# Routed experts: a dense dispatch table, one GpSimd loop over pairs of blocks, and two output buffers

**Profile.** One profiled execution on the slowest core, in us unless ns is written; L12 is line 12 of the kernel. 1 busy time (PEld: TensorE's weight loads), 2 busy tenths in 40 slices (PEclk: granted clock), 3 DMA queues, 4 the chain that ended last, 5 costly groups with the idle time before them and its releaser, 6 DMA issues.

```text
span 2725.8 us, 31532 instructions
## 1 busy us (share of the span) xinstructions
PE 2318.4 (85%) x9706; PEld 1555.0 (57%) x9707; DVE 1465.6 (54%) x2086; ACT 944.8 (35%) x1289; POOL 710.7 (26%) x812
## 2 busy tenths in 40 slices
PE   7989999888778878899875889898998888899891
PEld 2544444665656656344632667676776666676671
DVE  2079999755656434112631566546445554545645
ACT  2141022211111133002212565446545554545542
POOL 0000000111112100000065444443444443444443
PEclk8999999778778879999886999999999998999996
DMA  7010000000000010621704898879778787878964
GB/s 237 1 62 31 31 31 0 1 1 1 1 1 1 1 62 1 223 110 31 274 24 155 268 319 291 268 213 333 231 232 267 241 274 212 277 236 242 312 162 146
DMA packets 99744, 395.39 MB, mean 145 GB/s; under 512 B 13411, under 2 KB 19678, under 8 KB 75102
## 3 DMA queue, kind: packets, MB, share of 16 engines
q1 hardware_dynamic: 65886, 279.09, 26.4%
q0 software_dynamic: 32640, 111.24, 18.2%
q10 hardware_dynamic: 1152, 4.19, 0.4%
HBM read 321.01 MB, written 73.47 MB: 145 GB/s over the span
## 4 chain that ended last, share of the span: by engine, by line
PE 46%; DMA 26%; POOL 11%; DVE 8%; issue 7%; ACT 2%; POOLq 1%; PEldq 0%; SPq 0%; DVEq 0%; PEld 0%; ACTq 0%
PE psum L875 42%; DMA moe_sum<-arena,idx_out 19%; DMA arena<-xn_tokens,idx_now 4%; POOL idx_hold L562 3%; POOL idx_out L562 3%; POOL dispatch L540 2%; POOL idx_last L562 2%; DMA arena<-in_ada_w_dram 1%; ACT arena L613 1%; PE psum L1240 1%; DVE arena L1484 1%; DVE arena L1474 1%; PE psum L1117 1%; DVE arena L1712 1%; DVE arena L1467 0%
## 5 line engine op out<-in xcount | busy, mean ns | idle before, releaser
L875 PE MATMUL psum<-arena 128*128 128x128 f32 (+6 forms) x3728 | 1037.7, 433 | 73.0 <-ACT arena L613 31.1
L875 PEld LDWEIGHTS psum<-arena 128*128 128x128 f32 (+3 forms) x3728 | 578.1, 198 | 513.9 <-issue 398.4
L613 ACT ACTIVATE arena<-psum 128x512 f32<-128x512 f32 (+4 forms) x367 | 239.8, 654 | 872.7 <-PE psum L875 459.8
L1651 DVE TENSOR_TENSOR wl<-raw,wh 128x2048 fp32r<-128x2048 f32 x96 | 216.5, 2283 | 77.3 <-ACT wh L613 77.3
L1688 DVE SCALAR_TENSOR_TENSOR arena<-arena,psum 128x128 f32<-128x128 f32 x204 | 61.7, 344 | 350.6 <-ACT arena L845 350.6
L1240 PE MATMUL psum<-ident,arena 128*128 128x128 f32 x824 | 150.3, 291 | 89.1 <-DMA arena<-xn_tokens,idx_now 88.9
L875 PE MATMUL psum<-wl,xT_high 128*128 128x512 f32 x816 | 201.9, 389 | 0.0
L576 POOL DMA_INDIRECT moe_sum<-arena,idx_out x105 | 166.8, 1588 | 108.0 <-POOL idx_last L562 54.4
L613 ACT ACTIVATE wh<-raw 128x2048 fp32r<-128x2048 f32 x96 | 180.2, 1915 | 6.0 <-DMA moe_sum<-arena 6.0
L562 POOL TENSOR_TENSOR idx_out<-idx_hold,idx_zero 128x1 int32<-128x1 int32 x105 | 88.0, 838 | 346.4 <-DMA moe_sum<-arena,idx_out 326.4
L1403 DVE MAX8 m<-arena 128x8 f32<-128x384 f32 (+5 forms) x192 | 171.5, 893 | 5.7
(11 more groups left out here) (303 smaller groups left out, 2907.2 us busy)
## 6 DMA issues: line engine op xcount, KB each, us to landing
raw<-in_exp_w_gate_dram SPq DMA_DIRECT2D x64, 1024.0 KB, 7.3
raw<-in_exp_w_up_dram SPq DMA_DIRECT2D x64, 1024.0 KB, 9.5
raw<-in_exp_w_down_dram SPq DMA_DIRECT2D x64, 1024.0 KB, 12.0
arena<-in_ada_w_dram SPq DMA_DIRECT2D x12, 2048.0 KB, 8.4
arena<-in_w_in_dram SPq DMA_DIRECT2D x5, 2048.0 KB, 7.7
arena<-in_x_dram SPq DMA_DIRECT2D x16, 512.0 KB, 12.4
arena<-in_w_out_dram SPq DMA_DIRECT2D x2, 2048.0 KB, 10.6
x_rows<-arena SPq DMA_DIRECT2D x8, 512.0 KB, 13.4
```

The source lines that it names most:

```text
L613: return act.activation(out_, in_, ACT.Copy, **kw)
L875: return pe.matmul(out_, lhsT, rhs, start=first, stop=last)
L1651: return tt(out_, x_, high.bitcast(F32), ALU.subtract)
```

**Old kernel.**

| what | before |
|---|---|
| time, median of 3 | 2735.28 us |
| profiled execution: time / span | 2727.66 / 2725.8 us |
| TensorE busy (whole span) | 2318.4 us, 85% |
| GpSimd busy | 710.7 us, 26% |
| gathers / scatters in the loop | 103 / 105 |
| first scatter to last scatter, start | 1480.6 to 2671.2 us |
| gather, issue to landing, min / median / max | 3.9 / 6.0 / 12.6 us |
| scatter, issue to landing, min / median / max | 6.0 / 7.5 / 11.5 us |

**Computes.**

```python
def moe_ffn(h, router_w, router_b, w_gate, w_up, w_down, s_gate, s_up, s_down):
    ...
    _, top_e = lax.top_k(jnp.where(expert_mask, choice, -jnp.inf), TOP_K)      # 8 of 64 experts
    ...
    counts = jnp.bincount(flat_e, length=N_EXPERTS)
    padded = (counts + MOE_BLOCK - 1) // MOE_BLOCK * MOE_BLOCK                 # blocks of 128 tokens
    ...
    def expert_block(args):
        tok, gt, e = args
        xb = jnp.take(xt, tok, axis=0, mode="fill", fill_value=0)
        hb = jax.nn.silu(xb @ w_gate[e]) * (xb @ w_up[e])
        return (hb @ w_down[e]) * gt[:, None].astype(xb.dtype)
    ...
    routed = jax.ops.segment_sum(y.reshape(cap, D), buf_tok, num_segments=n_tok)
    shared = (jax.nn.silu(xt @ s_gate) * (xt @ s_up)) @ s_down
    return (routed + shared).reshape(B, T, D)
```

**Modification.** The table holds the blocks of all experts one after another (256 columns, the first two and those past the end empty), for which VectorE makes the running sum of the block counts in six doubling steps; two TensorE products made it before. GpSimd no longer loops over experts: it loops over pairs of blocks, gathers first, reads both index columns from the table, and scatters from one of two halves of `ysb` by the parity of the block. ScalarE's copy waits for the scatter two back, not for the last one.

```diff
-        table_dram = nc.dram_tensor("dispatch", (P * NE * CAP, 2), I32).ap()
+        table_dram = nc.dram_tensor("dispatch", (P * COLS, 2), I32).ap()        # COLS = 256
...
-        xg, ysb, zero_rows = at(72, D), at(76, D), at(88, D)
+        xg, ysb, zero_rows = at(72, D), at(132, 2 * D), at(88, D)
...  GpSimd
-            def gather(g):
-                pool.indirect_dma_start(xg, None, xn_dram, bass.IndirectOffsetOnAxis(idx_now[:, 0:1], 0)).then_inc(s_gathered, 16)
...
-            def scatter(g):
-                pool.wait_ge(s_scattered, 16 * g + 16)
-                pool.sem_inc(s_paced, 1)
-                shift(idx_out, idx_hold, 3 * g + 4)
-                shift(idx_hold, idx_last, 3 * g + 5)
-                shift(idx_last, idx_now, 3 * g + 6)
-                pool.wait_ge(s_y_ready, g + 1)
-                pool.sem_inc(s_paced, 1)
-                pool.indirect_dma_start(acc_dram, bass.IndirectOffsetOnAxis(idx_out[:, 0:1], 0), ysb, None,
-                                        compute_op=ALU.add).then_inc(s_scattered, 16)
...
+            def step(pair, i):
+                g = pool.snap(pair * 2 + i)
+                pool.wait_ge(s_xg_read, g + 1)
+                pool.tensor_tensor(idx_now[:, 0:1], tbl[:, bass.ds((pair * 2 + i) * 2 + 4, 1)], idx_zero[:, 0:1],
+                                   ALU.add).then_inc(s_idx_g, 1)
+                pool.wait_ge(s_idx_g, g + 1)
+                pool.sem_inc(s_paced, 1)
                 pool.indirect_dma_start(xg, None, xn_dram, bass.IndirectOffsetOnAxis(idx_now[:, 0:1], 0)).then_inc(s_gathered, 16)
+                pool.wait_ge(s_scattered, g * 16 + 16)
                 pool.sem_inc(s_paced, 1)
+                pool.tensor_tensor(idx_out[i][:, 0:1], tbl[:, bass.ds((pair * 2 + i) * 2, 1)],
+                                   (idx_zero, idx_shift)[i][:, 0:1], ALU.add).then_inc(s_idx_s, 1)
+                pool.wait_ge(s_idx_s, g + 2)
+                pool.wait_ge(s_y_ready, g + 1)
+                pool.sem_inc(s_paced, 1)
+                pool.indirect_dma_start(acc_dram, bass.IndirectOffsetOnAxis(idx_out[i][:, 0:1], 0), ysb[:, i * D:(i + 1) * D], None,
                                         compute_op=ALU.add).then_inc(s_scattered, 16)
...
-            with pool.Fori(0, NE) as e:
-                nb = pool.value_load(ints[0:1, bass.ds(e, 1)], min_val=1, max_val=CAP)
-                b0 = pool.value_load(ints[0:1, bass.ds(e + NE, 1)], min_val=0, max_val=NE * CAP)
-                with pool.Fori(0, nb) as b:
...
+            with pool.Fori(0, pairs) as pair:
+                for i in range(2):
+                    step(pair, i)
...  ScalarE, at the start and in each block
-            act.activation(epsc[:, 2:3], epsc[:, 0:1], ACT.Copy).then_inc(s_y_ready, 2)
+            act.activation(epsc[:, 2:3], epsc[:, 0:1], ACT.Copy).then_inc(s_y_ready, 1)
...
-                    act.wait_ge(s_scattered, 16 * g + 48)
+                    act.wait_ge(s_scattered, 16 * g + 16)
                     act.wait_ge(s_y_full, g + 1)
-                    copy(ysb, bank(5, 2)).then_inc(s_y_ready, 1)
+                    act.sem_inc(s_paced, 1)
+                    copy(ysb[:, bass.ds(((g + 1) & 1) * D, D)], bank(5, 2)).then_inc(s_y_ready, 1)
...  TensorE
-                        pe.wait_ge(s_y_ready, g + 3)
+                        pe.wait_ge(s_y_ready, g + 2)
...  VectorE, ahead of the dispatch lists
+            for n in range(6):
+                dst, far = run[n % 2], 1 << n
+                dve.tensor_copy(dst[:, 0:far], src[:, 0:far])
+                link(tt(dst[:, far:NE], src[:, far:NE], src[:, 0:NE - far], ALU.add))
+                src = dst
```

More of the change, by code:

```diff
@@ L42 @@
 CAP = T // P
+COLS = 256
 NEG, TAKEN, TAKEN_CUT = -1e30, -3e38, -2e38
@@ L179, in build @@
         xp = at(96, NT * D).rearrange("p (t d) -> p t d", t=NT)
-        tbl = at(128, NE * CAP * 2).bitcast(I32)
+        tbl = at(128, COLS * 2).bitcast(I32)
         condrep = at(132, NK * P).rearrange("p (k n) -> p k n", k=NK)
@@ L206, in build @@
         rowc = sb("rowc", [P, 2 * H])
-        ints = sb("ints", [1, 2 * NE + 1], I32)
+        ints = sb("ints", [1, 2 * NE + 2], I32)
         m8 = sb("m8", [P, 8])
@@ L219, in build @@
         nbf = pre[1][:, 192:256]
-        nbc = pre[1][0:NE, 256:384]
-        idx_now, idx_last, idx_hold, idx_out, idx_zero = (sb(n, [P, 1], I32) for n in (
-            "idx_now", "idx_last", "idx_hold", "idx_out", "idx_zero"))
+        run = [pre[1][:, 256 + NE * i:256 + NE * (i + 1)] for i in range(2)]
+        idx_now, idx_out0, idx_out1, idx_zero, idx_shift = (sb(n, [P, 1], I32) for n in (
+            "idx_now", "idx_out0", "idx_out1", "idx_zero", "idx_shift"))
+        idx_out = (idx_out0, idx_out1)
         psum = ctx.enter_context(nc.psum_tensor("psum", [P, 8 * HALF], F32))
@@ L328, in build @@
         s_h2_full, s_h2_act, s_h2_dve, s_rl_full, s_rsc_ready = (sem(n) for n in ("h2_full", "h2_act", "h2_dve", "rl_full", "rsc_ready"))
-        s_mask_ready, s_pos_full, s_nbr_ready, s_nbt_full, s_nbt_ready = (sem(n) for n in ("mask_ready", "pos_full", "nbr_ready", "nbt_full", "nbt_ready"))
+        s_mask_ready, s_pos_full = (sem(n) for n in ("mask_ready", "pos_full"))
         s_lists_ready, s_tbl_init, s_filler_out, s_tbl_in = (sem(n) for n in ("lists_ready", "tbl_init", "filler_out", "tbl_in"))
@@ L440, in _ @@
                 sp.dma_start(x2r[t], x2_dram[TILE(t), :]).then_inc(s_x2_moved, 16)
-            sp.wait_ge(s_small_done, 7)
+            sp.wait_ge(s_small_done, 5)
             for t in range(NT):
@@ L513, in _ @@
                                channel_multiplier=0).then_inc(s_small_done, 1)
-            pool.iota(di[0][:, 0:NE], pattern=[[T, NE]], base=1, channel_multiplier=0).then_inc(s_small_done, 1)
-            pool.wait_ge(s_small_done, 2)
-            pool.tensor_copy(erow[:, :], di[0][:, 0:NE]).then_inc(s_small_done, 1)
             pool.iota(pay.rearrange("p (t k two) -> p t k two", t=NT, two=2)[:, :, :, 0:1],
@@ L519, in _ @@
             tv = tbl.rearrange("p (n two) -> p n two", two=2)
-            pool.iota(tv[:, :, 0:1], pattern=[[0, NE * CAP], [0, 1]], base=T, channel_multiplier=1).then_inc(s_tbl_init, 1)
-            pool.iota(tv[:, :, 1:2], pattern=[[0, NE * CAP], [0, 1]], base=0, channel_multiplier=0).then_inc(s_tbl_init, 1)
+            pool.iota(tv[:, :, 0:1], pattern=[[0, COLS], [0, 1]], base=T, channel_multiplier=1).then_inc(s_tbl_init, 1)
+            pool.iota(tv[:, :, 1:2], pattern=[[0, COLS], [0, 1]], base=0, channel_multiplier=0).then_inc(s_tbl_init, 1)
             pool.wait_ge(s_y1_full, 2 * NT)
@@ L544, in _ @@
             pool.dma_start(tbl, table_dram.rearrange("(p n) two -> p (n two)", p=P)).then_inc(s_tbl_in, 16)
-            for rows in (idx_now, idx_last, idx_hold):
-                pool.iota(rows[:, 0:1], pattern=[[0, 1]], base=T, channel_multiplier=1).then_inc(s_idx_s, 1)
             pool.wait_ge(s_xn_out, 16 * NT)
@@ L549, in _ @@
             pool.iota(idx_zero[:, 0:1], pattern=[[0, 1]], base=0, channel_multiplier=0).then_inc(s_small_done, 1)
-            pool.wait_ge(s_small_done, 6)
-            pool.wait_ge(s_idx_s, 3)
+            pool.iota(idx_shift[:, 0:1], pattern=[[0, 1]], base=0, channel_multiplier=0).then_inc(s_idx_s, 1)
+            pool.wait_ge(s_small_done, 4)
+            pool.wait_ge(s_idx_s, 1)
             pool.wait_ge(s_tbl_in, 16)
@@ L555, in _ @@
             pool.wait_ge(s_cnt_ready, 1)
-            def gather(g):
+            def step(pair, i):
[5 more added lines that the diff above has]
+                pool.sem_inc(s_paced, 1)
                 pool.indirect_dma_start(xg, None, xn_dram, bass.IndirectOffsetOnAxis(idx_now[:, 0:1], 0)).then_inc(s_gathered, 16)
-            def shift(dst, src, done):
-                pool.tensor_tensor(dst[:, 0:1], src[:, 0:1], idx_zero[:, 0:1], ALU.add).then_inc(s_idx_s, 1)
-                pool.wait_ge(s_idx_s, done)
+                pool.wait_ge(s_scattered, g * 16 + 16)
@@ L574, in scatter @@
+                pool.wait_ge(s_idx_s, g + 2)
                 pool.wait_ge(s_y_ready, g + 1)
                 pool.sem_inc(s_paced, 1)
-                pool.indirect_dma_start(acc_dram, bass.IndirectOffsetOnAxis(idx_out[:, 0:1], 0), ysb, None,
+                pool.indirect_dma_start(acc_dram, bass.IndirectOffsetOnAxis(idx_out[i][:, 0:1], 0), ysb[:, i * D:(i + 1) * D], None,
                                         compute_op=ALU.add).then_inc(s_scattered, 16)
-            with pool.Fori(0, NE) as e:
-                nb = pool.value_load(ints[0:1, bass.ds(e, 1)], min_val=1, max_val=CAP)
-                b0 = pool.value_load(ints[0:1, bass.ds(e + NE, 1)], min_val=0, max_val=NE * CAP)
-                with pool.Fori(0, nb) as b:
[L583 to L589, removed]
-                    pool.sem_inc(s_paced, 1)
-                    gather(g)
@@ L593, in _ @@
[L593 to L600, removed]
```

(49 more changed lines are left out.)

**Forecast.** The prediction took GpSimd's serial loop to bound the routed experts. It counted on 70 us of at most 92 us, plus about 7 us for the first gather, less 2 to 4 us for the scan: net about 75 us, 2660 us (2615 to 2705).

**After the run.** New time over old: 0.9924, so faster.

The changed kernel takes 2706.9 us (median of 20 runs, 2685.3 to 2722.05); the kernel before took 2733.16 us in the same comparison (20 runs, 2712.39 to 2759.23). The medians differ by 26 us, a third of the 75 us forecast; the ratio over the compared runs is 0.9924, 95% interval 0.99 to 0.9948, which is some 21 us. The kernel is faster by about 1%, and its time lies just above the range of 2615 to 2705 us.

A forecast was written before the change was run, and what follows sets the result against it.

The forecast's parts named there:

- 75 us forecast: Whole kernel: the net saving predicted from the routed experts, the first gather and the longer scan, about 75 us.
- GpSimd's serial loop: Routed experts: scatter waits and gathers queued behind scatters were said to hold blocks at 11.4 us, against TensorE's own 10.5.
- 102 blocks times 0.9 us is 92 us at most: Routed experts: upper limit of the saving if every block ran at TensorE's own pace, 92 us.
- The 70 us term: Routed experts: the part of the 92 us limit counted on, since busier DMA engines would take the rest.
- The first gather comes 7 us sooner: Ahead of the expert loop: the first gather no longer stands behind a scatter and three copies, about 7 us saved.
- The scan of the block counts gives back 2 to 4 us: Ahead of the dispatch lists: VectorE's longer scan was estimated to cost 2 to 4 us.
- The DMA engines take some of the gain: Routed experts: the same bytes in less time push DMA toward 338 GB/s and 11.0 us blocks, a deduction of 22 us.
- The way to the other side: Routed experts: DMA engines, not GpSimd, hold blocks at 11.4 us or more; the longer scan remains: 2745 us; chance of slower 0.06.
- ScalarE gets two scatters' time through the second buffer: Routed experts: each ScalarE output copy gets two scatters' time; part of the 70 us, no size of its own.

**Why the prediction was wrong.**

Here the stretch of the routed experts is the time from the first turn (transpose) of a gathered block on TensorE to the last, and light loads are expert weights cut to an eighth of their bytes.

**The main cause.** The change gained 26 us and not 75 because TensorE waits in this stage for gathers that are slow, not for gathers that are issued late, and the change touches only the issue. They are slow because expert weights are still in flight in the same DMA engines when they are issued. With light loads TensorE's waits for gathers in the changed kernel fell from 63.0 to 1.6 us, the stretch from 1150.6 to 1085.3 us and the time from 2706.9 to 2644.8 us; the stretch of the kernel before fell as far, from 1177.0 to 1110.7 us, with its long GpSimd turn in place.

Point by point:

- *GpSimd's serial loop lies between 11.4 and 10.5 us per block, and TensorE waits 88.9 us for gathers that stood behind a scatter.* This is the step that failed. The two rows were true, the link between them was taken from a single expert's start in the chain, where two index copies took 2.03 us each. Even there the copies were done, at 2055.87 us, before the turn that freed the buffer ended at 2057.58 us; the gather was issued 1.85 us later and took 10.56 us, behind two loads of which the second landed at 2064.1 us. Over the whole stage 29 of the 31 gathers that TensorE waited for had been issued within 2.6 us of the turn that freed their buffer; what they lacked was not an early issue. The landing times say so: in the changed kernel 4.3 us (median) with no weight load in flight and 8.2 us behind two 1 MB loads, and these last hold 54.0 of 62.5 us of waits. And 22.9 of the 88.9 us were the very first gather.
- *102 blocks times 0.9 us is 92 us at most, 70 of it counted on.* The bound came near by luck: with light loads and the change in place the stretch is 92 us shorter than before. But 66 of these belong to the weight loads and 25 to the change. The 70 us term measured 26.4 us (1177.0 less 1150.6 us).
- *The first gather comes 7 us sooner.* From the start of the last shared expert's products (1459.75 and 1470.29 us) to the first turn it took 29.3 us before and 25.5 us after: 3.8 us. The scatter ahead of it went away, but the gather's issue took 2.95 us and it landed 10.5 us after it began, beside the weights of the first two experts.
- *The scan of the block counts gives back 2 to 4 us.* From the router's products to that same point it is 156.4 us before and 156.1 us after: nothing.
- *The DMA engines take some of the gain.* The right mechanism, booked as a deduction of 22 us, when it was the main term. The way to the other side that the prediction named, DMA engines and not GpSimd hold the block, had the cause; its 2745 us did not come, as other parts of the change made the kernel faster. An expert of one block moves 3 MB of weights, 0.5 MB of gather and 0.5 MB of scatter, about 4.2 million bytes; at the 11.1 us that such a block takes with light loads that would be 378 GB/s. No 100 us read from either trace has more than 338 GB/s, and the busiest 50 us of the changed kernel have 381 GB/s, so a run of short experts asks for about as much as the engines moved in their busiest 50 us. When each load waited for the one before, the gathers came in time (11.9 us of waits) but the weights did not, and the kernel took 2788.5 us. The Trainium skill, page "DMA: Bandwidth & Descriptors", section "Queues, rings and completion order", says that a DMA engine takes turns between the queues that have work for it, a packet at a time. No gather of the changed kernel got ahead that way: all 60 that were issued with a weight load in flight landed after the last of these loads, and the 26 that met only loads issued after them took 4.3 us.
- *ScalarE gets two scatters' time through the second buffer.* It did: its wait for scatters fell from 175.2 to 19.2 us. With this part alone undone it was 203.5 us again, and the stretch rose by 8 us only (the time was 2714.4 us, with an interval that includes the changed kernel's ratio). So most of the 175.2 us was off TensorE's path.

What did make the 26 us. The sum goes by the means of the two traces along TensorE's path through a block. From the last gate-and-up product to the turn of the hidden part (silu of the gate times the up product) it is 0.107 us less in each of 102 blocks (10.9 us, of which 3.0 us are the shorter waits for gathers). The down products take 0.05 us less (5.2 us), and from the last product of a block to the first of the next it is 0.10 us less (10.1 us). The 5.2 us are TensorE's clock: at 2.4 GHz the down products took 2.60 us in both kernels, but 13 blocks before and 10 after met a stretch at 1.2 GHz (granted clock 0.970 and 0.976 over the stage), and one trace of each can't tell whether that difference comes again. Two pieces were tried on their own. The dense table gives VectorE a shorter sum for the column of the gate, 75 ns in a register instruction and not 198 ns, between silu and product: put alone into the kernel before, with light loads, it shortened the stretch by 12.4 us. It was part of the change and not of the prediction. The other, the step from one expert to the next on TensorE (0.85 to 0.69 us, with light loads 0.97 to 0.76 us), is found in TensorE's second load of a count into a register, 0.65 us before and 0.32 us after with light loads. Why that load is shorter stays open: the step did not come back when GpSimd made its value loads again, nor when the gather was issued 0.44 us later, nor when the second output buffer had no room (0.70 us).

The chain that ended last is no measure of what a change can gain here. On the page the scatters held 19% of the span before and 1% after, the gathers 4% and 11%, TensorE's products 42% and 59%, for about 1% of the time: scatter, gather and products ran side by side, and the chain named one of them.

**What to carry to other kernels.**

Before an engine's order is blamed for a late transfer, split its lateness in two, issue behind what it waited for and landing behind issue, over all its instances and by what else was in flight; only the first part is gained by issuing it earlier. For the second, look at which transfers had been issued ahead of it and had not landed. A long share in the chain that ended last is no bound on a gain when other loops of nearly the same length run beside it: cut one of them to next to nothing and measure what is left. And small register sums behind a wait on the path, 0.12 us each here, can be worth more than a buffer.

**What the runs showed of the hardware.**

- A gather of 0.5 MB landed in 4.3 us (median) with light loads beside it and took up to 12.2 us among full ones. Long landings came behind loads issued before the gather: behind two of these it took 8.2 us (median of 44 in the changed kernel), with loads issued only after it 4.3 us (median of 26). Scatters took 7.5 us before the change and 8.3 us after it (median from issue to landing), with light loads 6.1 and 6.5 us.
- Behind waits for gathers TensorE's granted clock was at 0.5 (1.2 GHz), after the first blocks for 64.9 us in all in the kernel before, for 47.8 us in the changed one and never with light loads; in the changed kernel 36 products took 10.16 us after a wait of 4.49 us and 8.47 us elsewhere.
- A copy of one index column on GpSimd takes 0.19 us, and often 2.03 us while VectorE subtracts two large SBUF operands (2.28 us each). The Trainium skill, page "GPSIMD Engine Reference", section "Specifications", says that GpSimd shares its SBUF interfaces with VectorE and contends with its instructions that have two SBUF inputs; the trace agrees. That cost was real, and off the path.
- TensorE's loads of a count into a register took 0.74 us on average where they overlapped an indirect DMA being issued by GpSimd (94 of 128, kernel before with light loads) and 0.37 us elsewhere. That the issue slows them is not shown: with the changed kernel's gather issued 0.44 us later, the first load of an expert still took 0.72 us and the second 0.32 us.
